# Compressed-block pages on 64 partitions with 2 KB each, and a first layer on four 64x64 tiles of the array, in a hybrid mLSTM and sparse-attention decoder step

### What does this kernel compute?

```python
CMP_BLK = 32; PAGE_SIZE = 128; N_KV = 2; N_HD = 64

def nsa_compress(kb, w1, w2, pe):            # kb (B, T, G, D), w1 (32 * 64, 64), w2 (64, 64)
    B, T, G, D = kb.shape
    nc = T // CMP_BLK
    blk = kb.reshape(B, nc, CMP_BLK, G, D) + pe[None, None, :, None, :]
    flat = jnp.moveaxis(blk, 3, 2).reshape(B, nc, G, CMP_BLK * D)
    return jax.nn.gelu(flat @ w1) @ w2

# in nsa_cmp_sel, over the cached pages of a sequence, and over the prompt's own tokens
kcmp = nsa_compress(kc, p['cmp_w1'][0], p['cmp_w2'][0], p['cmp_pe'][0])
vcmp = nsa_compress(vc, p['cmp_w1'][1], p['cmp_w2'][1], p['cmp_pe'][1])
```

### What does the change do?

A page of the compressed keys and values is stored as 64 rows (features) of 2 KB in place of 128 rows of 1 KB. Even pages go to partitions 0 to 63 and odd ones to 64 to 127. The first layer contracts one token (64 rows) in a matmul, 32 steps in place of 16, and each step has four matmuls with 64 rows by 64 columns: two halves of the rows (even and odd pages) by two halves of the columns (keys and values). Each streams 128 columns, as before. The prompt's own blocks are read where they lie, with a stride of 32 tokens, and `turn_pairs` and its place over the second buffer are gone; the position term gets 64 matmuls of its own. The second layer has 64x64 weights and four matmuls. Two banks of psum are used in turn by sequence, the GELU runs as two instructions for each of two halves, and keys and values of a sequence are done in one go, so that the mLSTM pieces stand between whole sequences. The first-layer weights are held on both halves of the partitions (2 MB in place of 1 MB). The pool in HBM becomes two arrays, one for this stage and one for the selected branch, whose page loads keep their form but read contiguous rows.

```diff
-def first_layer(nc, w1, psum, bank, width, kv, rows):
-
-
-
-    for j in range(CB // 2):
-        for g in range(2):
-            last = nc.tensor.matmul(psum[g * HD:(g + 1) * HD, bank, 0:width], w1[:, kv, j, :], rows(g, j),
-                                    start=(j == 0), stop=(j == CB // 2 - 1))
+def first_layer(nc, w1, out, rows):
+
+    for j in range(CB):
+        for r in range(2):
+            for kv in range(2):
+                last = nc.tensor.matmul(out(kv, r), w1[r * HD:(r + 1) * HD, kv, j, :], rows(kv, r, j), start=(j == 0), stop=(j == CB - 1))
     return last
...
-        kv_in = [sb(f"kv{b}", [P, NPAGE, 2 * PAGE]) for b in range(2)]
-        kv1_at = nc.sbuf_base - 4 * NPAGE * 2 * PAGE
-        NPR = TP // 2
-        pairs = tile_at("sab_pairs", [P, 2, 2, NPR + CB // 2], kv1_at)
+        NROW = PAGE // CB
+        bank = lambda n, r: 3 * (n % 2) + r
+        kv_in = [sb(f"kv{b}", [P, NPAGE // 2, 4 * PAGE]) for b in range(2)]
...
-        w1, w2, pb = dead("w1", [P, 2, CB // 2, HD]), dead("w2", [P, 2, P]), dead("pb", [P, 8])
-        act_out, act_own = dead("act", [P, 2, 2, P]), dead("act_own", [P, 2, NCMP])
+        w1, w2, pb = dead("w1", [P, 2, CB, HD]), dead("w2", [P, HD]), sb("pb", [P, 8])
+        act_out, act_own = dead("act", [P, 2, 2, P]), dead("act_own", [P, 2, P // NCMP, NCMP])
+        pe_rows = sb("pe", [HD, 2, CB])
...
-                if n == 1:
-                    eng.wait_ge(S["own1_ready"], 2)
                 if n >= 2:
-                    eng.wait_ge(S["layer1_ready"], 2 * (n - 1))
+                    eng.wait_ge(S["layer1_ready"], n - 1)
                 for e, g in zip(some, page):
-                    eng.dma_start(kv_in[n % 2][:, e, :], A["pool"][ds(g, 1), :, 0:2 * PAGE].rearrange("a p x -> (a p) x")
+                    r = e % 2
+                    eng.dma_start(kv_in[n % 2][r * HD:(r + 1) * HD, e // 2, :], A["pool_cmp"][ds(g, 1), :, :].rearrange("a p x -> (a p) x")
                                   ).then_inc(done[n % 2], 16)
-
-        def turn_pairs(copy, kv):
-            for g in range(2):
-                for odd in range(2):
-                    copy(pairs[odd * HD:(odd + 1) * HD, kv, g, 0:NPR],
-                         zn[g * HD:(g + 1) * HD, Q_KCMP - 4 + kv, odd:TP:2]).then_inc(S["turned_pairs"], 1)
...
-            def own_first(kv):
-                if kv == 0:
-                    pe.wait_ge(S["w_loaded"], 32)
-                    pe.wait_ge(S["pe_loaded"], 32)
-                    pe.wait_ge(S["turned_pairs"], 8)
-                first_layer(nc, w1, psum, kv, NCMP + 1, kv, lambda g, j: pairs[:, kv, g, j:j + CB // 2 * NCMP + 1:CB // 2]
-                            ).then_inc(S["own1_ready"], 1)
+            def own_first():
+                pe.wait_ge(S["w_loaded"], 32)
+                pe.wait_ge(S["pe_loaded"], 16)
+                first_layer(nc, w1, lambda kv, g: psum[kv * HD:(kv + 1) * HD, g, 2 * P:2 * P + NCMP],
+                            lambda kv, g, j: zn[g * HD:(g + 1) * HD, Q_KCMP - 4 + kv, j:TP:CB])
+                for j in range(CB):
+                    for kv in range(2):
+                        last = nc.tensor.matmul(psum[kv * HD:(kv + 1) * HD, 0, 3 * P:3 * P + 1], w1[0:HD, kv, j, :], pe_rows[:, kv, j:j + 1],
+                                                start=(j == 0), stop=(j == CB - 1))
+                last.then_inc(S["own1_ready"], 1)
 
             def own_second():
                 pe.wait_ge(S["own_act"], 2)
                 pe.wait_ge(S["vec_copied"], 4)
-                nc.tensor.matmul(psum[:, 2, 0:NCMP], w2[:, 0, :], act_own[:, 0, :], start=True, stop=True)
-                for r in range(0, P, NCMP):
-                    mm = nc.tensor.matmul(psum[r:r + NCMP, 2, P:2 * P], act_own[:, 1, :], w2[:, 1, :], start=True, stop=True)
-                mm.then_inc(S["own2_ready"], 1)
-
-            def first(n, kv):
-                if kv == 0:
-                    pe.wait_ge(loaded[n % 2], 16 * (SP_N + ACT_N) * (n // 2 + 1))
-                    pe.wait_ge(loaded_soft[n % 2], 16 * POOL_N * (n // 2 + 1))
+                second_layer(lambda g: act_own[0:HD, g, 0, :], lambda g: act_own[HD:P, g, :, :].rearrange("p r b -> p (r b)"), NCMP
+                             ).then_inc(S["own2_ready"], 1)
+
+            def second_layer(of_keys, of_values, width):
+                for g in range(2):
+                    nc.tensor.matmul(psum[g * HD:(g + 1) * HD, 2, 0:width], w2[0:HD, :], of_keys(g), start=True, stop=True)
+                for g in range(2):
+                    mm = nc.tensor.matmul(psum[:, 2, P + g * HD:P + (g + 1) * HD], of_values(g), w2[HD:P, :], start=True, stop=True)
+                return mm
+
+            def first(n):
+                pe.wait_ge(loaded[n % 2], 16 * (SP_N + ACT_N) * (n // 2 + 1))
+                pe.wait_ge(loaded_soft[n % 2], 16 * POOL_N * (n // 2 + 1))
                 if n == 0:
-                    pe.wait_ge(S["own_act"], kv + 1)
+                    pe.wait_ge(S["own_act"], 2)
+                elif n == 1:
+                    pe.wait_ge(S["qk_copied"], 3)
+                    pe.wait_ge(S["weighted_ready"], 1)
                 else:
-                    pe.wait_ge(S["act_ready"], 2 * (n - 1) + kv + 1)
-                c = lambda g, j: slice((2 * kv + g) * PAGE // 2 + j * PAGE // CB, (2 * kv + g) * PAGE // 2 + (j + 1) * PAGE // CB)
-                first_layer(nc, w1, psum, kv, NB, kv, lambda g, j: kv_in[n % 2][:, :, c(g, j)]).then_inc(S["layer1_ready"], 1)
+                    pe.wait_ge(S["act_ready"], 2 * (n - 1))
+                x = kv_in[n % 2][:, :, :].rearrange("p i (k g j b) -> p k g j i b", k=2, g=2, b=NROW)
+                first_layer(nc, w1, lambda kv, r: psum[kv * HD:(kv + 1) * HD, bank(n, r), 0:NB],
+                            lambda kv, r, j: x[r * HD:(r + 1) * HD, kv, :, j, :, :]).then_inc(S["layer1_ready"], 1)
 
             def second(n):
                 pe.wait_ge(S["act_ready"], 2 * n + 2)
@@ -1058,9 +1060,7 @@
                     pe.wait_ge(S["copied"], n + 1)
                 else:
                     pe.wait_ge(S["copied"], 1)
-                nc.tensor.matmul(psum[:, 2, 0:NB], w2[:, 0, :], act_out[:, n % 2, 0, :], start=True, stop=True)
-                nc.tensor.matmul(psum[:, 2, P:2 * P], act_out[:, n % 2, 1, :], w2[:, 1, :], start=True, stop=True
-                                 ).then_inc(S["layer2_ready"], 1)
+                second_layer(lambda g: act_out[0:HD, n % 2, g, :], lambda g: act_out[HD:P, n % 2, g, :], NB).then_inc(S["layer2_ready"], 1)
...
             queries_keys()
             spread_row(a, "diag_a_ready", "arow_ready")
-            own_first(0)
+            own_first()
             scores()
             spread_row(M, "diag_m_ready", "mrow_ready")
             last_entries()
-            bias_part(0)
-            bias_part(1)
-            own_first(1)
-            bias_part(2)
-            bias_part(3)
-            first(0, 0)
+            for q in range(4):
+                bias_part(q)
+            first(0)
             own_second()
-            first(0, 1)
             from_state((0, 1))
-            first(1, 0)
+            from_state((2, 3))
+            first(1)
             second(0)
-            from_state((2, 3))
-            first(1, 1)
             turn_inter()
-            first(2, 0)
+            from_step()
+            first(2)
             second(1)
-            from_step()
-            first(2, 1)
             spread_scales()
             for n in range(3, NSEQ):
-                first(n, 0)
+                first(n)
                 second(n - 1)
                 if n < 7:
                     update(2 * (n - 3))
+                    update(2 * (n - 3) + 1)
                 if n == 5:
                     turn_out()
-                first(n, 1)
-                if n < 7:
-                    update(2 * (n - 3) + 1)
             second(NSEQ - 1)
...
-                act.wait_ge(S["layer1_ready"], 2 * n + kv + 1)
+            def gelu(n, r):
+                act.wait_ge(S["layer1_ready"], n + 1)
                 if n >= 2:
                     act.wait_ge(S["layer2_ready"], n - 1)
-                nc.scalar.activation(act_out[:, n % 2, kv, :], psum[:, kv, 0:NB], ACT.Gelu_apprx_tanh, bias=pb[:, kv:kv + 1]
-                                     ).then_inc(S["act_ready"], 1)
-
-            for g in range(2):
-                act.dma_start(pairs[:, :, g, NPR:], A["cmp_pe"]).then_inc(S["pe_loaded"], 16)
+                out = act_out[:, n % 2, :, :].rearrange("p g (i r b) -> p g i r b", r=2, b=NROW)
+                src = psum[:, bank(n, r), 0:NB]
+                for g in range(2):
+                    ins = nc.scalar.activation(out[:, g, :, r, :], src.rearrange("p (g i b) -> p g i b", g=2, b=NROW)[:, g], ACT.Gelu_apprx_tanh,
+                                               bias=pb[:, 0:1])
+                ins.then_inc(S["act_ready"], 1)
+
+            act.dma_start(pe_rows[:, :, :], A["cmp_pe"]).then_inc(S["pe_loaded"], 16)
...
```

(67 more changed lines are left out.)

### What did one profiled run look like?

The page is one execution under the profiler, slowest core; times in us unless marked ns, Lnnn a source line. Parts: engine busy times, 40 slices in busy tenths (PEclk is TensorE's granted clock), DMA queues, the critical chain, the costliest instruction groups (busy, mean ns, idle before and its releaser), DMA issues. The chain is left out here.

```text
span 2435.7 us, 40582 instructions
## 1 busy us (share of the span) xinstructions
PE 2265.1 (93%) x15929; PEld 2069.8 (85%) x15929; DVE 1076.9 (44%) x2444; ACT 694.2 (29%) x1396; POOL 417.6 (17%) x380
## 2 busy tenths in 40 slices
PE   8999986877988989999899999999999999999996
PEld 7799964774565669999899968999999999999995
DVE  2213354226667671132236124367555554552336
ACT  4212243104656660011243013443111111121123
POOL 0000021330332312112011100111212212122220
PEclk9999996888999999999999999999999999999998
DMA  4211114977443431111311345222111111111312
GB/s 143 95 49 44 27 6 134 296 251 286 157 140 122 145 128 52 57 52 40 124 39 32 114 163 208 67 66 74 53 44 44 53 44 44 43 42 42 118 40 80
DMA packets 114155, 228.80 MB, mean 94 GB/s; under 512 B 23379, under 2 KB 76276, under 8 KB 110573
## 3 DMA queue, kind: packets, MB, share of 16 engines
q1 hardware_dynamic: 88106, 178.97, 22.5%
q0 software_dynamic: 10368, 28.33, 3.7%
q10 hardware_dynamic: 15490, 18.91, 2.3%
HBM read 202.91 MB, written 27.45 MB: 95 GB/s over the span
## 5 line engine op out<-in xcount | busy, mean ns | idle before, releaser
L88 PE MATMUL psum<-x_half_high,ff_half 128*128 128x352 f32 x3240 | 789.8, 323 | 9.2 <-POOL ff_half L69 4.3
L88 PEld LDWEIGHTS psum<-x_half_high,ff_half 128*128 128x128 f32 x3240 | 566.5, 189 | 10.8 <-POOL ff_half L69 5.4
L88 PE MATMUL psum<-h_again_low,ff_half 128*128 128x352 f32 x1176 | 378.0, 321 | 0.0
L69 POOL TENSOR_TENSOR ff_half<-ring,ff_half 128x1024 fp32r<-128x1024 f32 (+2 forms) x85 | 177.3, 2086 | 749.9 <-ACT ff_half L3082 749.9
L88 PEld LDWEIGHTS psum<-h_again_low,ff_half 128*128 128x128 f32 x1176 | 221.9, 189 | 0.0
L3082 ACT ACTIVATE ff_half<-ring 128x1024 fp32r<-128x1024 f32 (+2 forms) x88 | 78.0, 888 | 428.6 <-PE psum L88 407.9
L88 PE MATMUL psum<-merged_high,oq_half 128*128 128x352 f32 x768 | 189.7, 328 | 9.3 <-DVE oq_half L69 7.7
L88 PE MATMUL psum<-mid_low,ff_half 128*128 128x352 f32 x516 | 166.8, 323 | 0.0
L88 PEld LDWEIGHTS psum<-merged_high,oq_half 128*128 128x128 f32 x768 | 136.1, 191 | 9.9 <-DVE oq_half L69 8.0
L88 PE MATMUL psum<-x_half_high,mg_w_high 128*128 128x352 f32 x384 | 123.9, 323 | 1.2 <-ACT gated L2154 1.2
L88 PE MATMUL psum<-h_again_low,mg_w_high 128*128 128x352 f32 x384 | 123.1, 321 | 0.0
(11 more groups left out here) (560 smaller groups left out, 4214.1 us busy)
## 6 DMA issues: line engine op xcount, KB each, us to landing
na_kv<-in_pool SPq DMA_DIRECT2D x128, 128.0 KB, 3.6
na_kv<-in_pool POOLq DMA_DIRECT2D x128, 128.0 KB, 4.1
sab_kv<-in_pool SPq DMA_DIRECT2D x96, 128.0 KB, 4.6
mg_w<-in_w_merge SPq DMA_DIRECT2D x15, 768.0 KB, 4.4
sab_kv<-in_pool POOLq DMA_DIRECT2D x88, 128.0 KB, 4.5
ring<-in_f_wu SPq DMA_DIRECT2D x22, 512.0 KB, 3.6
ring<-in_f_wg SPq DMA_DIRECT2D x22, 512.0 KB, 3.5
sab_kv<-in_pool ACTq DMA_DIRECT2D x72, 128.0 KB, 6.1
```

Source lines behind the costliest of these rows:

```text
L69: return engine.tensor_tensor(low, x, high.bitcast(F32), ALU.subtract)
L88: ins = nc.tensor.matmul(out, w[a], x[b], start=first and n == 0, stop=last and n == 2)
```

### How long did it take before?

| what | value |
|---|---|
| median of 3 runs | 2440.03 us (2437.02 to 2445.13) |
| the profiled execution, its own time | 2437.33 us |
| its span in the profile | 2435.7 us |
| TensorE busy over the span | 2265.1 us (93%) |
| VectorE, ScalarE, GpSimd busy | 1076.9, 694.2, 417.6 us |
| moved by DMA | 228.80 MB, mean 94 GB/s |
| page loads of this stage | 256 of 128.0 KB: 96 SyncE, 88 GpSimd, 72 ScalarE |
| first page load issued, first matmul on pages, last one begun | 401.8, 429.6, 542.3 us |

### Did it help?

Change in run time: +1.3%.

The changed kernel takes 2470.92 us (median, 2464.27 to 2478.18), the kernel before 2438.81 us in the same comparison. The ratio is 1.013, with a 95% interval of 1.0114 to 1.0146: 32 us slower. The forecast was 10 us faster.

A forecast was written before the change was run, and what follows sets the result against it. The prediction took the stage from 402 to 532 us as bound by page loads: 8 us gained in six sequences, 2 us on sequence 1, own blocks about even, in sum 10 us less, 2430 us; range 2410 to 2450 us.

The forecast's parts named there:

- What bounds the stage: Stage from 402 to 532 us: bound by its page loads, DMA engines busy 0.95 of the time at 309 GB/s.
- The rate of the new loads: Page loads of the stage: 2 KB rows taken as about 9% faster than 1 KB rows.
- The pace of the last six sequences: Page loads from 440 to 531.7 us: 15.3 us a sequence becomes 14.0, gaining 8 us in six sequences.
- The four tiles: First layer on TensorE: row halves overlap like column halves, 256 records at 29 to 34 ns take 7.4 to 8.7 us.
- The rival that I had named: First layer: four tiles don't run at once, 256 records take 14.9 us, kernel 2465 us; slower overall was given 0.20.
- The own blocks: Prompt's own blocks: 8.48 us wait lost, matmuls 5.8 to some 13 us, 3 us more weight DMA; about even.
- the loads of sequence 1: Page loads of sequence 1: no longer wait for the own blocks, a gain of 2 us.

### Why was the prediction wrong?

The kernel was forecast 10 us faster, 2430 us, and it is 32 us slower, 2470.92 us against 2438.81 us. The direction is wrong, and the time lies outside the range. The main cause, 24 of the 32 us, is that each page load now fills 64 adjacent partitions in place of 128.

**What bounds the stage: right.** The stage lives on its page loads. Before, the DMA engines were busy 0.95 of the time at 309 GB/s, and TensorE waited 18.6 us for pages. The whole loss lies in this stage: the one behind it begins 35.0 us later, and the span grew by 33.5 us.

**The rate of the new loads: wrong in its sign, and the main cause.** I took 2 KB rows to be 9% faster than 1 KB rows, from a stretch in which larger rows moved 364 GB/s. Those rows went to all 128 partitions; these go to 64 adjacent ones, and I priced the size of the row and not where it lands. The new loads move 234 to 266 GB/s with the DMA engines full (a busy share of 0.96 to 1.05). Putting only the page loads of the changed kernel back on 128 partitions with 1 KB each gave 308 GB/s and 2446.34 us, ratio to the kernel before 1.0033 (1.0022 to 1.0044), which takes away 24 of the 32 us. Putting only the 64-partition loads into the kernel before cost it the same 24 us (2463.42 us, 1.0098, 1.0081 to 1.0115). With pieces of 1 KB on the same 64 adjacent partitions the rate stayed at 248 GB/s; with the same 64 rows of 2 KB on every other partition it was 294 GB/s at a DMA share of 0.89, and the kernel took 2448.27 us. So the cause is that each load fills one contiguous half of the partitions. The pace of the last six sequences, which I had brought from 15.3 to 14.0 us, is 17.2 us in the changed kernel (starts from 478.97 to 564.90 us, five steps). In the kernel before it was 14.3 us (460.26 to 531.70 us), so the 15.3, an average from 440 us on, was itself too long for this pace.

The Trainium skill, "SBUF — State Buffer", section "Door 1: The DMA port swizzle", says the same in its own terms: a DMA's bandwidth follows how many of the 16 ports its partitions reach, 0 to 63 reach only 8 of them, and bit 6 of the partition number picks the other 8. By that rule, every other partition reaches all ports, and the run with this placement agrees: 294 against 234 GB/s in the same 30 us stretch. The page measures 196 GB/s for one transfer of 1 MiB to 64 partitions and 328 for 128. Here loads to the lower and the upper half alternated, and 234 to 266 GB/s came out, so alternating does not give the rate back. "DMA: Bandwidth & Descriptors" in the Trainium skill, section "Rules for kernel authors", advises one 128-partition transfer in place of two to disjoint halves; these runs agree.

**The four tiles: right.** I forecast that halves of the rows overlap as halves of the columns do, 7.4 to 8.7 us for 256 records. The three first layers of the changed kernel without a break took 8.8 to 9.8 us (8.76 at 466.29 us, 8.86 at 530.95, 9.77 at 443.74, at granted clocks of 0.82, 0.81 and 0.73), a little over the forecast, and 7.22 us at a granted clock of 1.00 with the later page loads left out. The rival that I had named, four tiles that don't run at once and a time of 2465 us, came near the measured time but did not happen: a time that fits is no evidence for its mechanism.

**Feeding TensorE: missed.** The 256 matmuls of a first layer take twice the instructions in the same time, and I gave that no price. In the changed kernel TensorE was idle 23.6 us of the stage in eight breaks marked "issue" (time in which it waited for nothing that the profile shows), up to 4.5 us in the midst of one first layer; the kernel before had none there. The trace shows what these breaks are. Each of the eight begins a whole multiple of 256 TensorE instructions (matmul records and weight loads) after the first one. Each ends 1.3 to 1.8 us after a 16 KB packet of the instruction queue q8 has landed (136 such packets in the whole trace, against 34478 matmul records and weight loads, one for every 254): the longest break ends at 490.45 us, after a packet that took from 487.79 to 489.08 us. So these breaks end with the arrival of TensorE's next instructions. When such a packet was asked for is not in the trace, so what held it back is argued from the runs, not shown. With the page loads of sequences 2 to 7 left out, first layers ran without a break while the DMA share was 0.01, and a break of 1.71 us came back behind a 2 MB store. With pages on 128 partitions 8.2 us of idle "issue" are left. On every other partition two breaks are left, 2.8 us, and the last five first layers run without any, though the DMA share is still 0.89; there TensorE waits 1.1 to 3.0 us for pages before each of them, in which its instructions can arrive. The breaks are not a cost to be added to the 24 us: with the loads made fast most of them go too. The Trainium skill, "Runtime: NRT & Kernel Launch", section "Instruction fetch mechanics", has the instructions refilled in blocks of 256 by the engine's own DMA queue, which agrees with the 256 instructions between breaks and with the packets of 16 KB. It calls the cost of a block boundary mostly hidden; here, with the DMA engines full, a break at one was up to 4.5 us.

**The own blocks: wrong.** I called them about even. The first matmul on the cached pages starts 14.1 us later, at 443.74 us; with the page loads on 128 partitions it starts at 440.27 us, so 3.5 of the 14.1 us belong to the loads. The wait for the copies of the prompt's own blocks, 8.5 us, became a wait of 3.52 us for 2 MB of weights, but the matmuls and their breaks ran from 412.25 to 432.8 us, against 5.8 us of matmuls before. The position term alone held TensorE from 422.99 us on, 9.8 us with a break of 2.59 us. I had taken 34 ns a record from the second run of 64 on the own blocks, which ran at a granted clock of 1.00. The first run of 64 in the same rows took 57 ns a record (3.63 us) at 0.50. The position term's matmuls, two halves of the columns like those, took 56 ns (5.68 us for 102) at a granted clock of 0.50, while the 230 records on four tiles ahead of them took 28 ns each (6.40 us) at the same clock. That is the lower of the two levels, 1.2 GHz; it was granted from 400 to 444 us, and in the kernel before the clock had risen by 423 us. I had also given the loads of sequence 1 a gain of 2 us, as they no longer wait for the own blocks. GpSimd did issue its first one 6.2 us earlier (419.97 us), but ScalarE issues its nine pages after its own work on these blocks, 14.1 us later than before (446.58 against 432.48 us). Not all of this reaches the end: with pages on 128 partitions, cutting the position term to one step brought the first pages 6.9 us forward and the next stage 3.4 us.

**What stays open.** With the pages on 128 partitions the changed kernel is still 8 us above the kernel before. With the position term cut as well it is 4 us above by the ratio (1.0018, 1.0002 to 1.0035) and 8 us by the medians (2444.65 against 2436.82 us); the two kernels are not told apart. The traces show candidates. The 64 matmuls on the states now run in one piece after the first sequence, 12.25 us, where two pieces took 3.73 and 3.63 us before; the granted clock from 440 to 470 us is 0.62 against 0.94. The page loads wait longer for a free buffer: the first buffer is free at 453.5 us in place of 440.3, the DMA share from 443 to 455 us is 0.48 against 0.98, and the queue of SyncE waits for first layers 17.0 us in all against 4.6 (9.5 with pages on 128 partitions). None of these was isolated.

**Without most of the page loads.** With three quarters of them left out, the changed kernel took 2439.3 us in one run, the time of the kernel before. Its first pages came 12.0 us later than there (441.58 against 429.64 us) and its third sequence 19.3 us later (479.59 against 460.26 us); sequences 10 us apart gave that back, and the next stage began at 543.69 against 544.59 us.

### What carries over to other kernels?

Price a load by the partitions that it fills before the size of its rows: 64 adjacent partitions cost 14 to 24% of the rate here (234 to 266 against 308 GB/s), even with loads to both halves in flight, and the same rows spread over every other partition lost 5% (294 GB/s). When a layout change makes twice as many short matmuls while the DMA engines are full, look for idle "issue" within one group of matmuls, and take the time of a short matmul from a row at the clock that its stretch is granted and with as many tiles in use (56 and 28 ns a record here, on two and on four tiles at 0.50). When the measured time falls on a rival's number, still test the rival's mechanism.

### What was not expected of the hardware?

- A load of 128 KB to 64 adjacent partitions: 234 to 266 GB/s at a DMA share of 0.96 to 1.05, the same with pieces of 1 KB (248) as of 2 KB; to every other partition 294 at 0.89.
- TensorE stops for 2 to 4.5 us inside a row of matmuls that wait for no data, while the DMA engines are full, and goes on 1.3 to 1.8 us after a 16 KB packet of instructions has landed; with the DMA engines idle, 256 records of four 64x64 tiles run in 7.22 us, 28 ns each.
- Sixty-four matmul records of 128x4 took 12.25 us in one stretch at a mean granted clock of 0.57, and 7.4 us in two pieces at 1.00 before.
